# Reordering VectorE's work around the rotary queries in a two-block transformer kernel

### What is the reference?

```python
def apply_rope(x, cos, sin):
    half = ROPE_DIM // 2
    x1, x2 = x[..., :half], x[..., half:]
    return concatenate([x1 * cos - x2 * sin, x2 * cos + x1 * sin], axis=-1)

def mla_branch(q_c, kv_c, k_r, ...):
    q = (rmsnorm(q_c, q_norm_g) @ w_uq).reshape(b, s, N_HEADS, QK_DIM)     # s = 256, 8 heads
    q_nope = q[..., :NOPE_DIM]                                             # 128 wide
    q_rope = apply_rope(q[..., NOPE_DIM:], cos, sin)                       # 64 wide
    kv = (rmsnorm(kv_c, kv_norm_g) @ w_ukv).reshape(b, s, N_HEADS, NOPE_DIM + V_DIM)
    k_nope, v = kv[..., :NOPE_DIM], kv[..., NOPE_DIM:]
    k_rope = apply_rope(k_r, cos, sin)
    o = block_causal_attention(q_nope, q_rope, k_nope, k_rope, v)
    return o.reshape(b, s, N_HEADS * V_DIM) @ w_mla_out
```

### Which lines change?

In `query` DVE now forms the four products of the two halves of the rotary queries with cosine and sine in one go, into four quarters of `x32`, a buffer that is not in use then, and its signal to PE goes with the fourth product. Then DVE splits the keys' weights, waits until its own writes are done (`settle`), combines the products with four instructions into the same `q_rot` as before, and splits the values' and the convolution's weights. The six waits of DVE on its own steps inside `query` are gone down to that one `settle`. The number of products and of combining instructions stays the same, and so do their sizes.

```diff
--- before.py
+++ after.py
@@ -1388,24 +1388,22 @@
                 mark(for_act)
                 split_x([(0, 4)], conv_c, x_hi, x_lo)
 
+                turned_q = q_rot.rearrange("p (i e) t -> p i e t", e=2)
+                r1_cos, r2_sin, r2_cos, r1_sin = (x32[:, 2 * i:2 * i + 2, :] for i in range(4))
+
                 def query(j):
-                    c = cos1.unsqueeze(1).broadcast_to([P, 2, T])
-                    s = sin1.unsqueeze(1).broadcast_to([P, 2, T])
                     r1, r2 = four(0, psd)[:, 0:2, :], four(0, psd)[:, 2:4, :]
-                    dve.tensor_tensor(rope_a[:], r1, c, ALU.mult)
-                    step(dve.tensor_tensor(rope_b[:], r2, s, ALU.mult))
-                    turned_q = q_rot.rearrange("p (i e) t -> p i e t", e=2)
-
-                    def combine(to, combined):
-                        for e, part in enumerate((first, second)):
-                            ins = dve.tensor_tensor(turned_q[to, :, e, :], rope_a[part], rope_b[part], combined)
-                        return ins
-                    step(combine(first, ALU.subtract))
-                    dve.tensor_tensor(rope_a[:], r2, c, ALU.mult)
-                    step(dve.tensor_tensor(rope_b[:], r1, s, ALU.mult))
-                    return combine(second, ALU.add)
+                    for dst, r, table in ((r1_cos, r1, cos1), (r2_sin, r2, sin1), (r2_cos, r2, cos1),
+                                          (r1_sin, r1, sin1)):
+                        ins = dve.tensor_tensor(dst, r, table.unsqueeze(1).broadcast_to([P, 2, T]), ALU.mult)
+                    return ins
                 units(1, query)
-                units(3, None)
+                units(1, None)
+                settle()
+                for to, a, b, combined in ((first, r1_cos, r2_sin, ALU.subtract), (second, r2_cos, r1_sin, ALU.add)):
+                    for e, part in enumerate((first, second)):
+                        dve.tensor_tensor(turned_q[to, :, e, :], a[part], b[part], combined)
+                units(2, None)
                 units(1, lambda j: dve.tensor_copy(vals, psa[:].rearrange("p (a b) t -> p a (b t)", a=2)))
 
                 dve.wait_ge(act_out, seen.more(act_out, 2))
```

### Where does the old version spend its time?

The page is one execution under the profiler, slowest core; times in us unless marked ns, Lnnn a source line. Parts: engine busy times, 40 slices in busy tenths (PEclk is TensorE's granted clock), DMA queues, the critical chain, the costliest instruction groups (busy, mean ns, idle before and its releaser), DMA issues.

```text
span 2021.6 us, 36795 instructions
## 1 busy us (share of the span) xinstructions
PE 1981.4 (98%) x14375; PEld 1849.4 (91%) x14394; DVE 1376.5 (68%) x1680; ACT 1050.5 (52%) x1317; POOL 33.6 (2%) x37
## 2 busy tenths in 40 slices
PE   9999999999999999999999999999999999999998
PEld 8999999999998999999999999889788788998887
DVE  6555876665557655686665556685788877558886
ACT  5444545454347444545544345544577644646775
POOL 0000000000000000000000000000100001001000
PEclk9999999999999999999999999999999999999999
DMA  8555554355554555554355555442699743028993
GB/s 295 180 181 186 175 190 158 125 167 186 181 180 161 190 184 187 172 191 163 118 170 187 180 182 179 146 146 84 243 365 370 295 135 133 21 82 313 366 367 142
DMA packets 89663, 388.06 MB, mean 192 GB/s; under 512 B 10096, under 2 KB 10096, under 8 KB 74832
## 3 DMA queue, kind: packets, MB, share of 16 engines
q1 hardware_dynamic: 88992, 383.87, 54.6%
q0 software_dynamic: 560, 2.67, 0.3%
HBM read 385.45 MB, written 1.05 MB: 191 GB/s over the span
## 4 chain that ended last, share of the span: by engine, by line
PE 91%; DVE 4%; ACT 2%; issue 2%; DVEq 1%; DMA 0%; ACTq 0%; SPq 0%
PE psa L1886 61%; PE psd L1886 19%; DVE w_lo L1137 1%; PE psa L2492 1%; PE psa L2165 1%; DVEq L1122 1%; PE psa L1935 1%; PE psd L2501 0%; PE psa L2070 0%; PE psd L1928 0%; ACT w_hi L757 0%; PE psd L2185 0%; DVE x_lo L1150 0%; PE psd L2051 0%; PE psa L1940 0%
## 5 line engine op out<-in xcount | busy, mean ns | idle before, releaser
L1137 DVE TENSOR_TENSOR w_lo<-raw,w_hi 128x1024 fp32r<-128x1024 f32 x500 | 593.1, 1228 | 131.4 <-ACT w_hi L757 128.8
L1886 PE MATMUL psa<-x_hi,w_hi 128*128 128x256 f32 x1696 | 486.0, 287 | 12.4 <-DVE x_lo L1150 5.3
L1886 PE MATMUL psa<-x_lo,w_hi 128*128 128x256 f32 x1696 | 480.9, 284 | 0.0
L1886 PE MATMUL psa<-x_hi,w_lo 128*128 128x256 f32 x1696 | 480.9, 284 | 0.0
L757 ACT ACTIVATE w_hi<-raw 128x1024 fp32r<-128x1024 f32 x250 | 263.0, 1052 | 277.7 <-PE psa L1886 276.1
L1886 PEld LDWEIGHTS psa<-x_hi,w_hi 128*128 128x128 f32 x1696 | 326.5, 193 | 17.3 <-DVE x_lo L1150 7.2
L1886 PEld LDWEIGHTS psa<-x_lo,w_hi 128*128 128x128 f32 x1696 | 326.5, 193 | 0.3
L1886 PEld LDWEIGHTS psa<-x_hi,w_lo 128*128 128x128 f32 x1696 | 326.5, 192 | 0.0
L1886 PE MATMUL psa<-y_hi,w_hi 128*128 128x256 f32 x1008 | 284.8, 283 | 1.5 <-DVE y_lo L1150 1.5
L1886 PE MATMUL psa<-y_hi,w_lo 128*128 128x256 f32 x1008 | 284.8, 283 | 0.0
L1886 PE MATMUL psa<-y_lo,w_hi 128*128 128x256 f32 x1008 | 284.6, 282 | 0.0
(11 more groups left out here) (406 smaller groups left out, 3355.9 us busy)
## 6 DMA issues: line engine op xcount, KB each, us to landing
raw<-weights SPq DMA_DIRECT2D x500, 512.0 KB, 4.6
raw<-weights SPq DMA_DIRECT2D x60, 1024.0 KB, 5.0
raw_y<-weights SPq DMA_DIRECT2D x36, 1024.0 KB, 5.0
x<-weights SPq DMA_DIRECT2D x18, 1024.0 KB, 4.9
h<-x_in SPq DMA_DIRECT2D x1, 1024.0 KB, 5.0
result<-h SPq DMA_DIRECT2D x2, 512.0 KB, 2.8
sml<-smalls POOLq DMA_DIRECT2D x1, 831.0 KB, 10.4
cst<-consts POOLq DMA_DIRECT2D x1, 747.5 KB, 7.8
```

Source lines behind the costliest of these rows:

```text
L1137: dve.tensor_tensor(w_lo[:, s, c], raw[:, s, c], w_hi[:, s, c], ALU.subtract).then_inc(lo_done, 1)
L1886: ins = pe.matmul(out, lhs, rhs, start=first and n == 0, stop=last and n == 2, skip_group_check=True)
```

### How fast was the old version?

| | |
|---|---|
| time, median of 3 runs | 2023.38 us (2018.43 to 2024.89) |
| time of the profiled execution | 2023.52 us |
| its span in the trace | 2021.6 us |
| PE busy | 1981.4 us, 98% of the span |
| DVE busy | 1376.5 us, 68% |
| ScalarE (ACT) busy | 1050.5 us, 52% |
| chain that ended last | PE 91%, DVE 4%, ACT 2%, issue 2%, DVE's queue 1% |
| DMA, the stream's queue | 383.87 MB, 54.6% of 16 engines' span |

### Faster or slower?

The kernel needs nearly the same time, 0.42% less.

The changed kernel takes 2013.77 us, the median of 9 runs (2009.8 to 2015.36), against 2023.03 us (9 runs, 2018.43 to 2025.59) for the kernel before beside it. The ratio is 0.9958, with a 95% interval from 0.9949 to 0.9967: faster by 0.33 to 0.51%, 8.5 us in the middle. The profiled execution took 2012.68 us.

What follows compares the result with a forecast made beforehand. PE was taken to bound the kernel, 98% of the span busy; pause and low clock, 3.9 us in each of two layers, gave 2023.4 - 7.8 = 2015.6 us, forecast as 2015.8, range 2011.5 to 2020.0 us.

Steps and rivals of the forecast that it cites:

- The sum: Ahead of the keys in each layer: pause 2.30 us plus low clock 1.61 us, together 3.9 us; 7.8 us for both layers.
- 2.30 of pause: PE ahead of the keys' first matmul, each layer: start at 324.42 instead of 322.12 us, costing 2.30 us.
- 1.61 of low clock: Behind that pause, each layer: clock 0.50 for 3.36 us, 15 matmuls that would take 1.75 us at full clock.
- the keys' split was to end 4.8 us later: DVE, first layer: products end near 319.0, the keys' split near 321.3 us, 0.8 us before PE wants it.
- all three splits were to end 12.3 us later: DVE, first layer: combining until about 324.1, other two splits end near 328.8 us, where all six ended before.
- a low clock that might stay: Some of the low clock may stay, so 2015.8 us was forecast instead of the sum's 2015.6 us.
- The feared pause at the values: Strongest way to a slower time: combining ahead of the values' split makes PE wait there at low clock; slower had 0.03.
- a keys' split 2.8 us later than placed: Condition for the slower time: first pause stays, another of about 2 us joins it, at 2028 us.
- 3.6 to 3.7 us were expected in each layer: Forecasts for the two put-back pauses ahead of the keys: 3.7 us (release late), 3.6 us (combining first), about 2021 us each.

### Why was the prediction right, and where its sizes were off?

**The cause.** In the kernel before, PE stood still for 2.13 us ahead of the keys in each layer, since DVE finished all the work on the rotary queries, combining included, before it split the keys' weights. The accumulators were not late there: DVE's signal went with the last combining instruction, and by DVE's timeline in the kernel before that one ended at 321.97 us, while the keys were due at 322.12, 0.12 us after the start of the queries' last matmul:

```profile
320.58 1.39 DVE L1401 TENSOR_TENSOR arena<-side,act_gate 64x512 f32<-64x512 f32 x2
```

The signal has to go with the products because the split now stands between them and the combining. The changed order gives PE both things that it needs in time: the accumulators, right after the four products, and the weights' low part 0.86 us before they are wanted. The keys now start 0.12 us after the last query matmul and at the full clock. With everything else of the change kept but PE's release put back behind the combining, PE paused 2.00 us and the kernel took 0.9987 of the time before; with the release early but the combining ahead of the split, it paused 2.03 us and took 0.9987; the change as a whole takes 0.9958. What pays is the end of PE's pause, and it takes both halves. The order of DVE's work by itself is worth little: with the release put back, the stretch from DVE's first rotary product to its copy of the values took 20.93 us in the layer where the clock fell, against 21.02 us before. The leaner `query`, with one `settle` where DVE waited three times (not six) on its own steps, is worth about 0.1 us in each layer: with the combining ahead of the split in both kernels, the pause is 2.03 us in place of 2.13. That these two kernels still took 0.13% less than before, 2.6 us, fits pauses shorter by 0.1 us and the low clock, which came in one layer of two in their traces.

**The sum.** Forecast were 3.9 us in each layer, 2.30 of pause and 1.61 of low clock, 7.8 us in all. Between two marks that both traces share, DVE's first rotary product and its copy of the values, the layers gained 3.86 and 3.85 us, 7.7 us. The low clock's own price can be read from the kernels with the pause put back, where it came in one layer only: that layer took 1.50 us longer than the other with the release late (20.93 against 19.43) and 1.51 us longer with the combining ahead of the split (20.97 against 19.46), a little less than the 1.61 of the sum. DVE's own times came as forecast too: reckoned from the first product, the keys' split was to end 4.8 us later and ended 4.75 us later (321.62 - 316.87); all three splits were to end 12.3 us later, and ended 12.28 us later.

**The time.** 2015.8 us was forecast and 2013.77 measured, in the range of 2011.5 to 2020.0, with the forecast direction; the ratio's 8.5 us, with an interval from 6.7 to 10.3 us (0.0033 and 0.0051 of 2023.03), holds the 7.7 of the traces. What lies between the two, 0.8 us, is within that interval, and no run here says what it is. Two points of the forecast were off. It left 0.2 us for a low clock that might stay at the keys; none stayed (1.00 from their first matmul). And its sum put the rest of the program at nothing, while low-clock stretches elsewhere come and go by some 3 us between executions: at one place the clock was 0.57 in two traces of the unchanged kernel and 1.00 in the third. That is part of why the runs of before spread over 7 us: among 34 runs of the unchanged kernel the mean granted clock was 0.997 in the shortest, of 2014.62 us, and 0.989 in one of 2026.74 us.

**The feared pause at the values** did not come. The forecast's way to a slower time was that the combining, moved ahead of the values' split, would make PE wait there. The combining ended at 324.51, and the two splits behind it at 329.15; the values' own half of that is done near 326.8, 1.4 us before PE comes to them at 328.2. By the rows, the condition given for that slower time, a keys' split 2.8 us later than placed, would not have brought a second pause either. As an estimate from them: the keys' split would end near 324.1, the combining 2.8 us later and the values' split another 2.3 us later, near 329.2; PE, with its 48 matmuls for the keys in 5.8 us (322.48 to 328.24 in the trace after), would come to the values near 329.9 at the earliest.

**The price of a pause** was treated in the forecast as one sum, pause plus low clock. The runs take it apart; the stretch in the third column is the one from DVE's first rotary product to its copy of the values:

| pause of PE ahead of the keys | low clock behind it | us of the stretch, layer by layer | ratio to before (95% interval) |
|---|---|---|---|
| none (the change) | in 0 layers of 2 | 17.18, 17.17 | 0.9958 (0.9949 to 0.9967) |
| 0.63 us (two combining instructions ahead of the keys' split) | 0 of 2 | 18.06, 18.06 | 0.9968 (0.9958 to 0.9979) |
| 1.32 us (three ahead of it) | 0 of 2 | 18.75, 18.78 | 0.9977 (0.9965 to 0.9989) |
| 2.00 us (PE's release behind the combining, keys' split early) | 1 of 2 | 19.43, 20.93 | 0.9987 (0.9978 to 0.9996) |
| 2.03 us (release early, all four combining instructions ahead of the split) | 1 of 2 | 19.46, 20.97 | 0.9987 (0.9977 to 0.9996) |
| 2.12 to 2.13 us (the kernel before) | 6 of 6, in three traces | 21.01 to 21.06 | 1 |

For the kernel before, counting the low clock in both layers was right. For the two pauses put back, 3.6 to 3.7 us were expected in each layer; 3.8 us were lost where the clock fell, and 2.3 us, the pause alone, where it stayed up (against the change's 17.18 and 17.17 us). Why a pause of 2.0 us brought the low clock in the second layer and not in the first stays open, and so does its share of the times without a trace.

The Trainium skill, in "Perfetto Trace Analysis", section "Optimization Strategies", says that where the matmul engine is idle waiting for another engine, the engine that blocks it on the critical path is the one to work on. This trace agrees: DVE is 68% busy before and after, and the order of its work alone moved PE's start by 2.3 us.

### What carries over to other kernels?

Where a saturated engine pauses, list everything that has to be there for its next instruction, and look at when each comes: here the named releaser was the weights' split, but with that brought forward and the accumulators' release left behind the combining, and so behind the split, a pause of 2.00 us in place of 2.13 us remained. A condition that was met in time before can become the late one in the new order. On the engine that feeds it, put first what frees accumulators and what splits the next weights, and behind that whatever is read only later. Then price the pause with the clock behind it, from several traces: 2.3 us of standing still came with a low clock that cost 1.5 to 1.6 us more.

### What did the runs show of the hardware?

The low clock did not follow every pause. Ahead of the keys, behind pauses of 0.63 and 1.32 us in a PE that was busy without a gap before them, the granted clock stayed at 1.00 in 4 cases of 4; behind 2.00 to 2.04 us it fell in 2 of 4; behind 2.12 and 2.13 us in 6 of 6. It fell to 0.50, half the rate: 15 matmuls took 3.36 us, where 28 fit at 1.00. The length of a pause alone does not tell whether the clock falls. At a place far behind the change, with a pause of 1.97 to 1.99 us in all eight traces, it fell in four of them. In a repeat of the kernel before, it stayed at 1.00 in the 4 us behind a pause of 2.41 us (from 1612.39); in the first trace of before it was 0.61 in the 4 us behind one of only 1.26 us (from 1429.42). What decides it stays open. The Trainium skill, in "TensorE: Matmul & The Clock Gate", Part 1, lists two states of TensorE's clock gate, 1.2 and 2.4 GHz; the rows agree, with 0.50 and 1.00 (values between them are windows that hold some of each).
